# Two early weight pieces on ScalarE's queue, and the last residual split between GpSimd and VectorE with one store per queue

**Profile.** One profiled execution on the slowest core, in us unless ns is written; L12 is line 12 of the kernel. 1 busy time (PEld: TensorE's weight loads), 2 busy tenths in 40 slices (PEclk: granted clock), 3 DMA queues, 4 the chain that ended last, 5 costly groups with the idle time before them and its releaser, 6 DMA issues.

```text
span 425.4 us, 3667 instructions; the slowest of 8 cores (420.1 to 425.4 us)
## 1 busy us (share of the span) xinstructions
PE 312.8 (74%) x1302; PEld 119.5 (28%) x1302; DVE 185.0 (43%) x456; ACT 77.7 (18%) x182; POOL 88.6 (21%) x85
## 2 busy tenths in 40 slices
PE   1779899999999996768206755766666596756695
PEld 0258575743444321213101211121010032201122
DVE  0054634113230022033547759754795545445454
ACT  1023214152151200021400400310012010000002
POOL 1040000000000000000702434342444425434500
PEclk9999899999999999898755966595555559565579
DMA  7999999999999999999999999999999999999991
GB/s 194 322 341 339 325 342 337 338 334 334 340 338 346 341 336 346 325 344 302 345 331 344 335 342 344 341 331 341 336 340 333 327 341 330 341 342 341 327 351 62
DMA packets 20629, 138.75 MB, mean 326 GB/s; under 512 B 2481, under 2 KB 3057, under 8 KB 4738
## 3 DMA queue, kind: packets, MB, share of 16 engines
q1 hardware_dynamic: 10640, 69.70, 49.3%
q0 software_dynamic: 9808, 68.69, 47.3%
q10 hardware_dynamic: 162, 0.13, 0.1%
HBM read 138.24 MB, written 0.26 MB: 326 GB/s over the span
## 4 chain that ended last, share of the span: by engine, by line
DMA 47%; PE 38%; DVE 5%; issue 5%; POOL 2%; SPq 1%; ACT 1%; DVEq 0%; ACTq 0%; POOLq 0%
DMA uv<-in_experts,idx 35%; PE PS L444 7%; PE PS L422 7%; DMA raw<-in_o 7%; DMA xT_all<-in_xT_all 5%; PE PS L770 4%; PE PS L529 4%; PE PS L462 2%; POOL uv L394 2%; PE PS L647 2%; PE PS L646 2%; PE PS L688 1%; PE PS L487 1%; SPq L340 1%; PE PS L577 1%
## 5 line engine op out<-in xcount | busy, mean ns | idle before, releaser
L770 PE MATMUL PS<-uv,diag 128*64 128x512 f32 x256 | 104.1, 911 | 78.4 <-DVE diag L1299 78.1
L394 POOL DMA_INDIRECT uv<-in_experts,idx x63 | 77.3, 1227 | 263.9 <-DVE idx L1197 147.2
L1292 DVE SCALAR_TENSOR_TENSOR uv<-uv,h2n 128x1024 f32<-128x1024 f32 x64 | 78.6, 1228 | 83.5 <-DMA uv<-in_experts,idx 83.1
L770 PEld LDWEIGHTS PS<-uv,diag 128*64 128x64 f32 x256 | 17.8, 181 | 153.7 <-DVE diag L1299 130.5
L971 ACT ACTIVATE dots<-dots 128x1 f32<-128x1 f32 x64 | 12.9, 203 | 172.7 <-DVE uv L1292 172.5
L422 PE MATMUL PS<-raw,silu_c 128*32 128x512 f32 x160 | 24.8, 732 | 13.0 <-DMA raw<-in_mod 13.0
L1299 DVE TENSOR_SCALAR diag<-stacked_i,dots,gate_w 128x64 f32<-128x64 f32 x64 | 19.9, 311 | 3.1 <-ACT dots L971 3.1
L529 PE MATMUL PS<-wkv,xT_all 128*128 128x192 f32 x96 | 19.4, 364 | 2.3 <-DMA xT_all<-in_xT_all 2.3
L422 PE MATMUL PS<-raw,h2T 128*64 128x512 f32 x64 | 19.5, 761 | 0.8 <-ACTq L814 0.8
L529 PEld LDWEIGHTS PS<-wkv,xT_all 128*128 128x128 f32 x96 | 18.0, 215 | 6.2 <-DMA xT_all<-in_xT_all 3.9
L444 PE MATMUL PS<-raw,hT 128*64 128x512 f32 x72 | 16.5, 598 | 0.0
(11 more groups left out here) (258 smaller groups left out, 346.3 us busy)
## 6 DMA issues: line engine op xcount, KB each, us to landing
raw<-in_mod SPq DMA_DIRECT2D x20, 1024.0 KB, 18.6
raw<-in_pq SPq DMA_DIRECT2D x8, 1024.0 KB, 33.8
raw<-in_ga SPq DMA_DIRECT2D x4, 1024.0 KB, 22.5
xT_all<-in_xT_all SPq DMA_DIRECT2D x3, 1024.0 KB, 29.7
raw<-in_v SPq DMA_DIRECT2D x3, 1024.0 KB, 20.5
raw<-in_u SPq DMA_DIRECT2D x3, 1024.0 KB, 22.6
raw<-in_pa SPq DMA_DIRECT2D x3, 1024.0 KB, 19.5
raw<-in_o SPq DMA_DIRECT2D x3, 1024.0 KB, 27.0
```

The source lines that it names most:

```text
L394: nc.gpsimd.indirect_dma_start(out=uv[:, n % N_UV, :], out_offset=None, in_=inp["experts"], in_offset=bass.IndirectOffsetOnAxis(ap=idx[:, ...
L770: last = nc.tensor.matmul(half_rows(h, 6), diag[:, n % 8, :], uv[:, n % N_UV, D + h * CH:D + (h + 1) * CH], start=n == 0, stop=n == SLOTS - 1)
L1292: nc.vector.scalar_tensor_tensor(out=u, in0=u, scalar=1.0, in1=h2n[:, :], op0=ALU.mult, op1=ALU.mult, accum_out=dots[:, n:n + 1]).then_inc ...
```

**Timings so far.**

| | before |
|---|---|
| median of 3 runs, us | 424.74 (424.29 to 435.25) |
| profiled execution, us | 427.16 |
| span of its slowest core, us | 425.4 (cores 420.1 to 425.4) |
| busy share: TensorE, VectorE, ScalarE, GpSimd | 74%, 43%, 18%, 21% |
| DMA | 138.75 MB, mean 326 GB/s |
| first matmul starts, us | 8.50 |
| issue to landing of the output stores, us | 1.9 to 2.0 (SyncE's queue), 2.2 (ScalarE's) |
| mean granted TensorE clock, slowest core | 0.803 |

**Reference program.**

```python
mod = silu(c) @ w_mod + b_mod                 # six vectors: sh1, sc1, gt1, sh2, sc2, gt2
hx  = rms_norm(x, g_pre1) * (1 + sc1) + sh1   # needs the first columns of mod
y   = merge(sgu(hx), mla(hx, ctx)) @ w_o
x   = x + gt1 * rms_norm(y, g_post1)
p   = peer(rms_norm(x, g_pre2) * (1 + sc2) + sh2)   # 64 gathers of 128 expert rows a core
out = x + gt2 * rms_norm(p, g_post2)          # the last lines of the kernel
```

**Change tried.** SyncE leaves out the second and the fourth entry of `LOADS`; ScalarE issues them first of all, ahead of `bs`. At the end the root's scale is folded into the product with the gate, the residual of the first 256 columns is added by GpSimd and that of the last 256 by VectorE, and each queue sends its 64 partitions in one store of 512 columns after both.

```diff
--- before.py
+++ after.py
@@ -92,6 +92,8 @@
 LOADS = pieces("mod2", "mod3", "latent", "mod0", "mod1", "uq", "uk", "v0") + [p for p in USED[PIECE_AT["v1", 0]:] if p[0] != "gt2"]
 LOADS[LOADS.index(("pq2", 0)):LOADS.index(("pq2", 0))] = [("gt2", 0), ("gt2", 1), ("gt2", 2)]
 LOADS += late
+
+ACT_SENDS = LOADS[1:4:2]
 
 PROJ = [c for c in ORDER if c not in ("latent", "uq", "uk")]
 STACKED = [c for c in PROJ if c[0:3] == "mod" or c[0:2] == "pq"]
@@ -328,6 +330,8 @@
             sp.dma_start(vecs[:, :], inp["vecs"]).then_inc(sem("vecs_in"), 16)
             for c, h in LOADS:
                 i = PIECE_AT[c, h]
+                if (c, h) in ACT_SENDS:
+                    continue
                 if (c, h) in late:
                     break
                 if BEFORE[i] is not None:
@@ -348,10 +352,10 @@
                     sp.wait_ge(sem("rows_cleared"), 1)
                     sp.dma_start(rows_in[0:ROWS, :], inp["rows"]).then_inc(sem("rows_in"), 16)
 
-            for n in range(2):
-                sp.wait_ge(sem("out_done"), n + 1)
-                sp.dma_start(out[:, n * COL:(n + 1) * COL], y_out[0:OWN, n * COL:(n + 1) * COL]).then_inc(sem("stored"), 16)
-            sp.wait_ge(sem("stored"), 32)
+            sp.wait_ge(sem("out_first_done"), 1)
+            sp.wait_ge(sem("out_last_done"), 1)
+            sp.dma_start(out[:, 0:CH], y_out[0:OWN, :]).then_inc(sem("stored"), 16)
+            sp.wait_ge(sem("stored"), 16)
 
         @block.gpsimd
         def _(pool):
@@ -403,6 +407,9 @@
                 i, src = PIECE_AT[c, h], gate_source(h)
                 pool.wait_ge(piece_used, BEFORE[i] + 1)
                 pool.dma_start(loaded(c, h)[:, 0:src.shape[1]], src).then_inc(sem(f"gate_in{h}"), 16)
+
+            pool.wait_ge(sem("z_first_set"), 1)
+            nc.gpsimd.tensor_tensor(y_out[:, 0:COL], z[:, 0:COL], x1_nat[:, 0:COL], ALU.add).then_inc(sem("out_first_done"), 1)
 
         @block.tensor
         def _(pe):
@@ -788,6 +795,8 @@
         @block.scalar
         def _(act):
             chain = Chain(act, sem("act_chain"))
+            for c, h in ACT_SENDS:
+                act.dma_start(loaded(c, h), inp[c][h]).then_inc(w_in[SLOT_OF[PIECE_AT[c, h]]], 16)
             act.dma_start(bs_rep[0:1, :, :].rearrange("p g t -> p (g t)"), inp["bs"]).then_inc(sem("bs_in"), 16)
 
             def stack(c):
@@ -979,10 +988,10 @@
             nc.scalar.activation(y_sq[:, :], bank(6), ACT.Square, accum_out=st(S_Y)).then_inc(sem("y_squared"), 1)
             act.wait_ge(sem("y_ssq"), 1)
             root(st(S_YR), PS[:, 4, 0:1], D, "y_root")
-            for n in range(2):
-                act.wait_ge(sem("out_done"), n + 1)
-                act.dma_start(out[:, CH + n * COL:CH + (n + 1) * COL], y_out[OWN:P, n * COL:(n + 1) * COL]).then_inc(sem("stored_act"), 16)
-            act.wait_ge(sem("stored_act"), 32)
+            act.wait_ge(sem("out_first_done"), 1)
+            act.wait_ge(sem("out_last_done"), 1)
+            act.dma_start(out[:, CH:D], y_out[OWN:P, :]).then_inc(sem("stored_act"), 16)
+            act.wait_ge(sem("stored_act"), 16)
 
         @block.vector
         def _(dve):
@@ -1319,8 +1328,12 @@
             for n in range(2):
                 mine = slice(n * COL, (n + 1) * COL)
                 dve.wait_ge(piece_used, PIECE_AT["gt2", 5 + n] + 1)
-                chain(nc.vector.tensor_tensor(z[:, mine], gate_bank(n), z[:, mine], ALU.mult))
-                nc.vector.scalar_tensor_tensor(out=y_out[:, mine], in0=z[:, mine], scalar=st(S_YR), in1=x1_nat[:, mine], op0=ALU.mult, op1=ALU.add).then_inc(sem("out_done"), 1)
+                gated_z = nc.vector.scalar_tensor_tensor(out=z[:, mine], in0=gate_bank(n), scalar=st(S_YR), in1=z[:, mine], op0=ALU.mult, op1=ALU.mult)
+                if n == 0:
+                    gated_z.then_inc(sem("z_first_set"), 1)
+                else:
+                    chain(gated_z)
+                    nc.vector.tensor_tensor(y_out[:, mine], z[:, mine], x1_nat[:, mine], ALU.add).then_inc(sem("out_last_done"), 1)
 
 
 def rope_tables(order):
```

**Effect.** Change in run time: +0.55%.

| | before | after |
|---|---|---|
| median, us | 424.74 | 427.11 (426.6 to 427.49, 5 runs) |
| ratio to before, 95% interval | | 1.0055 (1.0036 to 1.0073) |
| span of the slowest core, us | 425.4 | 425.3 (cores 423.4 to 425.3) |
| last output operation of VectorE ends, us (that core) | 422.70 | 419.62 |
| from there to the end of the span, us | 2.67 | 5.68 |

The changed kernel is slower by 2.3 us (1.5 to 3.1); 424.0 was forecast. Executions in the chip's slower state, such as the 435.25 us of the kernel before, are left out of every ratio here. The two spans are nearly equal, as the traced execution of the kernel before was a long one, 427.16 us against its median of 424.74; the traced one of the changed kernel took 427.11. So the spans don't show the loss. The last rows of the table show where it is: all arithmetic is done 5.68 us ahead of the end, where before it was 2.67 us.

A forecast was written before the change was run, and what follows sets the result against it. The prediction took the DMA transfers to bound the kernel, so only the time before them, the time after them and the bytes count. 424.74 less 0.45 (start) less 0.25 (end) gave about 424.0 us, range 422.9 to 425.4.

The forecast's parts named there:

- The transfers set the pace, and a late TensorE at the start is swallowed: Whole kernel: DMA share 9 tenths in nearly every slice; at least some 14 us of queued transfers hide TensorE's delay.
- TensorE finishes the pieces of `mod3` 3 to 4 us later, and the latent products slip by as much: Start: both queues share one bandwidth, so mod3's pieces land together and later; first latent products slip from 27.93 us.
- Bulk traffic 0.45 us earlier is worth 0.45 us: Start: ScalarE's idle queue issues the second piece at about 0.76 us, not 1.21; gain 0.2 to 0.8 us.
- GpSimd adds the first half in an estimated 0.75 us: End: GpSimd's 128x256 addition, sized from a 2232 ns 128x768 operation, about level with VectorE's own add.
- The gain of 0.4 us: End: VectorE's second product follows the first directly, 0.48 us saved, while GpSimd adds meanwhile; gain 0.4 us.
- The larger store costs 0.1 to 0.2 us: End: the last store carries twice the bytes, giving an estimated 0.1 to 0.2 us back.
- the sum's end: End of kernel: the 0.4 us arithmetic gain and the larger store's cost enter the sum as 0.25 us less.
- The rival for the slower side: Start: TensorE's lateness starves transfers or delays first gathers, 4 us reach the end: 428.5 us; over 2% slower 0.01.

**Why the prediction was wrong.**

It forecast 424.0 us, and the kernel takes 427.11 (before 424.74). The main cause is GpSimd's closing drain, the record named DRAIN with which GpSimd ends its program on the line of the end of the block. GpSimd's last work used to be issuing the late loads, until 403.8 us; its drain was over at 422.5 us, ahead of the stores' landing. The change gave GpSimd an addition that ends at 419.3 us, and the drain behind it lasted until 425.07 us, 2.2 us beyond the point at which ScalarE, the last of the others, was ready. The proof is a pair of runs of the kernel before. With one late wait added to GpSimd's program, and no operation, it was 2.8 us slower (1.8 to 3.7), with a drain of 5.70 us on every core. With an empty wait that ended some 4 to 6 us earlier, so that the drain was over ahead of the stores, it was 0.4 us slower (-0.2 to 1.0).

Point by point:

- The transfers set the pace, and a late TensorE at the start is swallowed: the outcome was right, but it was TensorE that caught up, and not the queued transfers that hid its delay. With the loads on two queues alone the ratio was 1.0002 (0.9993 to 1.0011).
- TensorE finishes the pieces of `mod3` 3 to 4 us later, and the latent products slip by as much: this didn't come. The first matmul starts at 15.42 us instead of 8.50, but the `mod3` products end at 21.95 instead of 21.05, the scale is ready at 24.07 instead of 23.99, and the latent products start at 27.63 instead of 27.93 (26.4 to 28.6 on the eight cores, 26.7 to 28.4 before). Three of the four pieces' products ran in one go in 4.55 us and the last eight in 1.07, where each eight had taken 1.93. So whether a slip of 4 us would have been swallowed wasn't tested.
- Bulk traffic 0.45 us earlier is worth 0.45 us: this term was mis-sized. It measured nothing (between 0.3 us faster and 0.5 slower). The head start was there and faded: in the run with the split loads alone the eight cores moved on average 130 GB/s in the first 4 us, against 73 in the kernel before, so 0.23 MB more, but 292 against 289 GB/s over the first 30 us, which is 0.07 MB or an estimated 0.2 us.
- GpSimd adds the first half in an estimated 0.75 us: 0.72, right. The gain of 0.4 us took VectorE's own addition to be as short as alone, and that was wrong: 0.66 us beside GpSimd's, and 0.42 in the run with both additions on VectorE. From the first product to the last output it is 1.57 us instead of 1.80: 0.2 gained. The Trainium skill, page "GPSIMD Engine Reference", section "1. Specifications", says that GpSimd shares its SBUF interfaces with VectorE and contends with VectorE instructions that have two SBUF inputs; these two durations agree with that.
- The larger store costs 0.1 to 0.2 us: mis-sized, and the prediction gave no row for it. With both additions on VectorE and the rest of the change kept, the kernel was 0.9 us slower than before (0.3 to 1.6), and its last store landed 3.2 us after its issue, not 2.2. As the split loads alone cost nothing, the stores are what is left; no run changed them alone. In the changed kernel this is hidden under the drain.
- The step that failed is the sum's end: it took the landing of the last store for the end of the kernel, as in the kernel before, and counted GpSimd's addition only up to the moment at which its result is there. What GpSimd still does behind its last operation had no term; it is 5.7 us, of which 2.2 stuck out. The rival for the slower side was named elsewhere too, in the start of TensorE, at 428.5 us.

The account of the two traces, on the slowest cores: 5.68 less 2.67 us from the last output to the end, 3.0 more; 0.2 less in the arithmetic; together 2.8 us. Measured are 2.3 (1.5 to 3.1). The difference of 0.5 is within the interval and isn't settled. Nor is why the kernel before with GpSimd's addition alone, with the old stores and loads, came out 3.7 us slower (2.8 to 4.7): from its last output to the end it is 5.64 to 5.72 us on the eight cores too, and so the same account gives 2.8.

**What to carry to other kernels.**

The kernel ends when the last engine has closed its program, not when the output has landed. So before you give an engine that is done early a last small job, look at its records on the line of the end of the block: how long its drain is, and whether it still fits under the landing of the stores. Here GpSimd's last instruction had to end about 6 us ahead of the end of the kernel, and a 0.72 us addition at the very end left its drain 2.2 us beyond all the others. Two stores per queue, of which the first leaves early, were better by 0.9 us than one that waits for both halves, as far as the runs can tell them from the rest.

**What the runs showed of the hardware.**

- GpSimd's drain at the end ends at the later of two times. One is about 5.7 us behind the end of its stream: its record lasted 5.70 us after a mere wait, 5.83 with a 0.1 us operation, 6.49 with one of 0.72 us. The other is 3.2 us behind the last packet of its own queue: 3.21 to 3.26 us on all eight cores of the kernel before. In the kernel before with the earlier empty wait both were seen in one execution: 5.70 us on a core where the stream's end decided, and 6.51 us on one whose last packet came at 418.8 us, 3.2 us ahead of the drain's end.
- SyncE and ScalarE close in 7 and 8 ns, VectorE and TensorE in 0.5 to 2 us, which is mostly the work still under way. The Trainium skill, page "VectorE: DVE Perf Modes", section "The DRAIN you can't avoid", says that the drains which the runtime puts before and after a kernel take about 12 ns on all five engines. The drains here stand on the line of the program's own block, so no run shows that they are the ones meant; SyncE's and ScalarE's agree in size, and GpSimd's 5.70 us does not.
- Two queues that were filled within half a microsecond did not share the bandwidth evenly. ScalarE's first 1 MB piece was issued at 0.76 us and SyncE's at 1.20; in the first 8 us ScalarE's queue moved 1.19 MB and SyncE's 0.23. ScalarE's first piece landed at 7.8 us and SyncE's at about 15.3, and all eight cores show the same order. The piece that TensorE needed first was on the queue that came second, so the first matmul started at 15.42 us and not at 8.50.
